# Second feed-forward: half of gate and value as seven products of sums in place of eight, down units between column blocks

### What does this kernel compute?

```python
h2 = rms_norm_2(x, g_ffn[i])                                   # x is 256 tokens x 2048
x = x + (jax.nn.silu(h2 @ w_gate[i]) * (h2 @ w_up[i])) @ w_down[i]
# w_gate, w_up: 2048 x 5632;  w_down: 5632 x 2048;  all float32
```

### Which lines change?

In column blocks 1 to 10 of the second feed-forward, the first half of the contraction (units 0 and 1 of gate and of value, 1024 of 2048 rows) is computed in another way. The two token halves and the two blocks of 512 rows make four quarters of the activations (a11, a12, a21, a22); the four weight blocks are B11 (gate 0), B12 (value 0), B21 (gate 1), B22 (value 1). The eight quarter products of 12 matmuls become seven (p1 to p7) of sums: four sums of activations are formed and split once (`token_sums`), and four sums of weights are formed by VectorE in each block (`form1` to `form4`), in place in the raw buffers. Each of the seven operands is split into `w_hi` and `w_lo` as a unit of its own. Three intermediate results, p1, p1+p6 and p1+p6+p7, are read in turn out of one PSUM bank by ScalarE, as is p5 from another, and added to the finished sums by VectorE (`gate_out`, `pair_out`); silu then acts on the gate in SBUF. Units 2 and 3 of gate and value and the down units stay whole products, loaded into four further buffers (`one_raw`).

A block is now 15 units in the order of `STEPS2`: two down units stand between the quarter products and two behind the value units. Down results go to the two halves of `aux` in PSUM. The evictions `gate_out` and `pair_out` stand on VectorE ahead of the remainders of later units. The first loop round and the last are written out, so the loop has 8 rounds. Block 0, and the four down units of the last block, are computed as before. In the embedding stage that follows, the load of `p` and its transposition come later than before.

The diff, cut to its core:

```diff
-        gate_tok, val_tok = view(5248, M, N), view(6272, M, N)
+        gate_tok, val_tok = view(4096, M, N), view(5120, M, N)
+        one_raw = [view(6144 + KU * N * c, KU * N) for c in range(4)]
+        quad = view(6144, 2 * KU, T)
+        sums = view(8192, 4, N)
+        gate_junk = view(4096, N)
         up_tok = [view(10752, M, N), view(11776, M, N)]
...
+        PAIRS2 = FS - 1
+        ROUNDS2 = PAIRS2 - 2
+        R2 = F2 + 8
+        T2 = R2 + 15 * (ROUNDS2 + 1)
+        units += [None] * (T2 + 19 - F2)
...
+        B11, B12, B21, B22 = range(4)
+        QUARTER = [("gate", 0), ("value", 0), ("gate", 1), ("value", 1)]
+        STEPS2 = ["p5", "p1", ("gate", 2), "p6", ("gate", 3), "p7", ("down", 0), "p2", ("down", 1), "p4", "p3",
+                  ("value", 2), ("value", 3), ("down", 2), ("down", 3)]
+        TAIL2 = STEPS2 + [("last", n) for n in range(NG)]
+        PART_OF = {"p1": B11, "p7": B11, "p5": B12, "p6": B12, "p4": B12, "p2": B21, "p3": B22}
+        FORM_OF = {"p5": 1, "p6": 2, "p7": 3, "p4": 4}
+        ones_of = lambda steps: [n for n, x in enumerate(steps) if not isinstance(x, str)]
+        ONES2, ONES2_TAIL = ones_of(STEPS2), ones_of(TAIL2)
...
+            def load_round2(i, before):
+                lo_before = [R2 - 15 + s + 1 for s in ONES2[4:]] if before else [F2] * 4
+                for c, s in enumerate(ONES2):
+                    kind, q = STEPS2[s]
+                    freed = lo_before[c] if c < 4 else R2 + ONES2[c - 4] + 1
+                    load_one(c, kind, q, i if kind == "down" else i + 1, times(i, 15, freed))
+                    if c == 5:
+                        load_quarter(B11, i + 2, times(i, 15, R2 + STEPS2.index("p7") + 1))
+                for k, name in ((B12, "p4"), (B21, "p4"), (B22, "p3")):
+                    load_quarter(k, i + 2, times(i, 15, R2 + STEPS2.index(name) + 1))
...
+            def split_part(i, u, part, form):
+                if form:
+                    act.wait_ge(form_done, times(i, 4, form))
+                else:
+                    act.wait_ge(raw_in[quarter_slot(part)], quarter_count(i, part))
+                act.wait_ge(unit_used, times(i, 15, u - SPL + 1))
+                act.activation(w_hi[:, u % SPL, :], raw[:, quarter_slot(part), :], ACT.Copy).then_inc(hi_done, 1)
+            def split_one(i, u, c):
+                act.wait_ge(one_in[c % 4], times(i, 32, 16 * (c // 4 + 1)))
+                act.wait_ge(unit_used, times(i, 15, u - SPL + 1))
+                act.activation(w_hi[:, u % SPL, :], one_raw[c % 4], ACT.Copy).then_inc(hi_done, 1)
...
+            def read_part(i, step_at, dst, bank, m, after_turn):
+                act.wait_ge(unit_used, times(i, 15, R2 + step_at + 1))
+                if after_turn:
+                    act.wait_ge(f_turned, times(i, 1, 1))
+                else:
+                    act.wait_ge(val_done, times(i, 1, 1))
+                act.activation(dst, bank, ACT.Copy, scale=r_col[:, m:m + 1]).then_inc(part_read, 1)
+            def gate_act(i):
+                act.wait_ge(gate_done, times(i, 2, 2))
+                act.wait_ge(part_read, times(i, 4, 4))
+                step(ACT.Silu, gate_tok, gate_tok, gate_acted)
...
+                def between(i, j):
+                    if j == 0:
+                        read_part(i, at("p1"), gate_tok[:, 0, :], both, 0, False)
+                    if j == 2:
+                        f_split(1, i)
+                        read_part(i, at("p6"), val_tok[:, 0, :], both, 0, True)
+                    if j == 4:
+                        read_part(i, at("p5"), val_tok[:, 1, :], cross, 1, True)
+                    if j == 7:
+                        read_part(i, at("p7"), gate_tok[:, 1, :], both, 1, False)
+                    if j == 9:
+                        gate_act(i)
+                def round2(i):
+                    for j in range(15):
+                        if j + SPL < 15:
+                            split2(i, j + SPL)
+                        else:
+                            split2(i + 1, j + SPL - 15)
+                        between(i, j)
...
+            def remainder_from(i, u, src):
+                v.wait_ge(hi_done, times(i, 15, u + 1))
+                v.tensor_tensor(w_lo[:, u % SPL, :], src, w_hi[:, u % SPL, :], ALU.subtract).then_inc(lo_done, 1)
...
+            def form(i, dst, a, b, n, after_lo, fresh):
+                if fresh is not None:
+                    for k in fresh:
+                        v.wait_ge(raw_in[quarter_slot(k)], quarter_count(i, k))
+                if after_lo is not None:
+                    v.wait_ge(lo_done, times(i, 15, after_lo + 1))
+                if n > 1:
+                    v.wait_ge(form_done, times(i, 4, n - 1))
+                v.tensor_tensor(quarter(dst), quarter(a), quarter(b), ALU.subtract).then_inc(form_done, 1)
+            def form1(i):
+                form(i, B12, B12, B11, 1, None, (B11, B12))
+            def form2(i):
+                form(i, B12, B22, B12, 2, R2 + STEPS2.index("p5"), (B22,))
+            def form3(i):
+                form(i, B11, B12, B11, 3, R2 + STEPS2.index("p1"), None)
+            def form4(i):
+                form(i, B12, B21, B12, 4, R2 + STEPS2.index("p6"), (B21,))
...
+            def token_sums():
+                v.wait_ge(turned, 23)
+                v.wait_ge(unit_used, F2)
+                own.order()
+                at = slice(0, 2 * KU)
+                v.tensor_tensor(quad, act_hi[1][:, at, :].bitcast(F32), act_lo[1][:, at, :].bitcast(F32),
+                                ALU.add).then_inc(vec_step, 1)
+                did()
+                own.order()
+                a11, a12 = quad[:, 0:KU, 0:P], quad[:, KU:2 * KU, 0:P]
+                a21, a22 = quad[:, 0:KU, P:T], quad[:, KU:2 * KU, P:T]
+                s1, s2, s3, s4 = (sums[:, n, :].rearrange("p (k t) -> p k t", k=KU) for n in range(4))
+                for dst, x, y, op in ((s1, a21, a22, ALU.add), (s2, s1, a11, ALU.subtract),
+                                      (s3, a11, a21, ALU.subtract), (s4, a12, s2, ALU.subtract)):
+                    v.tensor_tensor(dst, x, y, op).then_inc(sums_done, 1)
+                    did(sums_done)
+                    own.order()
+            def token_rest():
+                v.wait_ge(sums_hi, 1)
+                own.order()
+                at = slice(KU, 3 * KU)
+                v.tensor_tensor(act_lo[0][:, at, :].rearrange("p k t -> p (k t)"), sums.rearrange("p s n -> p (s n)"),
+                                act_hi[0][:, at, :].rearrange("p k t -> p (k t)"), ALU.subtract).then_inc(sums_lo, 1)
+                did(sums_lo)
...
+            def gate_out(i, after_step, b):
+                v.wait_ge(unit_used, times(i, 15, R2 + after_step + 1))
+                v.wait_ge(part_read, times(i, 4, 4))
+                for m in range(M):
+                    v.scalar_tensor_tensor(gate_tok[:, m, :], acc[:, b, m, :], r_col[:, m:m + 1], gate_tok[:, m, :],
+                                           ALU.mult, ALU.add).then_inc(gate_done, 1)
+            def pair_out(i, after_step, b):
+                v.wait_ge(unit_used, times(i, 15, R2 + after_step + 1))
+                for m in range(M):
+                    v.scalar_tensor_tensor(val_tok[:, m, :], acc[:, 1 - b, m, :], r_col[:, m:m + 1], val_tok[:, m, :],
+                                           ALU.mult, ALU.add).then_inc(pair_done, 1)
+                v.wait_ge(gate_acted, times(i, 1, 1))
+                v.wait_ge(pair_done, times(i, 2, 2))
+                v.tensor_tensor(val_tok, gate_tok, val_tok, ALU.mult).then_inc(val_done, 1)
+            def add_round2(i, after_step, n, src):
+                v.wait_ge(unit_used, times(i, 15, R2 + after_step + 1))
+                if n or not isinstance(i, int) or i:
+                    v.wait_ge(down_added, times(i, 4, n))
+                v.tensor_tensor(xc(n), src, xc(n), ALU.add).then_inc(down_added, 1)
...
+                def between(i, j, ends):
+                    if j == 0:
+                        form3(i)
+                    if j == 2:
+                        f_rest(1, i)
+                    if j == 3:
+                        form4(i)
                     if j == 7:
-                        up_product(gt + 1, 1, ut + 8)
-                    if j >= 8:
-                        add_down(gt + j - 6, gt + j - 6, j - 8, ut + j + 1)
-                    if j == 9:
-                        f_rest(1, last, KU)
-                    remainder(ut + j + SPL)
+                        add_round2(i, at(("down", 0)), 0, low)
+                        add_round2(i, at(("down", 1)), 1, high)
+                    if j == 8:
+                        gate_out(i, at("p4"), b)
+                    if j == 9 and not ends:
+                        form1(i + 1)
+                    if j == 11:
+                        pair_out(i, at(("value", 3)), b)
+                    if j == 12:
```

(256 more changed lines are left out.)

152 lines of the change are left out of this document (109 added, 43 removed).

### What does the profiler show before the change?

The page is one execution under the profiler, slowest core; times in us unless marked ns, Lnnn a source line. Parts: engine busy times, 40 slices in busy tenths (PEclk is TensorE's granted clock), DMA queues, the critical chain, the costliest instruction groups (busy, mean ns, idle before and its releaser), DMA issues.

```text
span 2531.7 us, 30119 instructions
## 1 busy us (share of the span) xinstructions
PE 2522.5 (100%) x12184; PEld 2115.1 (84%) x12184; DVE 1480.7 (58%) x1243; ACT 1108.2 (44%) x1023; POOL 41.0 (2%) x56
## 2 busy tenths in 40 slices
PE   9999999999999999999999999999999999999999
PEld 9988888888888888888888888888888888888887
DVE  5556555556666655667676656555555555555565
ACT  5444444544444444456544443343333333333353
POOL 0000000000000000000000000000000000000000
PEclk9999999999999999999999999999999999999999
DMA  8545465555555555555655455655555555555553
GB/s 268 190 148 172 152 234 183 183 187 193 183 184 189 190 184 193 187 169 187 224 187 193 166 187 187 230 188 184 190 191 189 193 186 195 188 193 187 192 182 120
DMA packets 238101, 476.63 MB, mean 188 GB/s; under 512 B 9974, under 2 KB 10550, under 8 KB 237254
## 3 DMA queue, kind: packets, MB, share of 16 engines
q1 hardware_dynamic: 234390, 460.25, 53.3%
q0 software_dynamic: 3600, 15.25, 1.8%
q10 hardware_dynamic: 32, 0.01, 0.0%
HBM read 471.28 MB, written 4.19 MB: 188 GB/s over the span
## 4 chain that ended last, share of the span: by engine, by line
PE 99%; ACT 0%; DVE 0%; issue 0%; DMA 0%; ACTq 0%; DVEq 0%
PE acc L1527 88%; PE acc L1520 6%; PE aux L1569 1%; PE aux L1768 1%; PE aux L1778 0%; PE acc L1576 0%; PE aux L1637 0%; PE aux L1618 0%; PE aux L1718 0%; PE aux L1610 0%; PE aux L1609 0%; PE aux L1675 0%; PE aux L1708 0%; PE aux L1729 0%; PE aux L1638 0%; PE aux L1701 0%
## 5 line engine op out<-in xcount | busy, mean ns | idle before, releaser
L1527 PE MATMUL acc<-w_hi,act_hi 128*128 128x512 f32 x3292 | 1290.2, 392 | 0.0
L1527 PE MATMUL acc<-w_hi,act_lo 128*128 128x512 f32 x3292 | 1281.9, 389 | 0.0
L1527 PE MATMUL acc<-w_lo,act_hi 128*128 128x512 f32 x3292 | 1281.0, 389 | 0.0
L1527 PEld LDWEIGHTS acc<-w_hi,act_lo 128*128 128x128 f32 x3292 | 617.9, 188 | 129.6
L902 DVE TENSOR_TENSOR w_lo<-raw,w_hi 128x2048 fp32r<-128x2048 f32 x216 | 495.0, 2292 | 393.4 <-ACT w_hi L618 393.4
L1527 PEld LDWEIGHTS acc<-w_hi,act_hi 128*128 128x128 f32 x3292 | 618.1, 188 | 127.9 <-issue 2.6
L1527 PEld LDWEIGHTS acc<-w_lo,act_hi 128*128 128x128 f32 x3292 | 618.3, 188 | 125.6
L618 ACT ACTIVATE w_hi<-raw 128x2048 fp32r<-128x2048 f32 x216 | 414.2, 1918 | 687.6 <-PE acc L1527 687.6
L897 DVE TENSOR_TENSOR w_lo<-raw,w_hi 128x2048 fp32r<-128x2048 f32 (+1 forms) x224 | 502.3, 2244 | 363.3 <-ACT w_hi L612 363.3
L612 ACT ACTIVATE w_hi<-raw 128x2048 fp32r<-128x2048 f32 (+1 forms) x224 | 420.6, 1878 | 652.8 <-PE acc L1527 586.3
L1237 DVE TENSOR_TENSOR mem<-acc,mem 128x1024 f32<-128x1024 f32 x80 | 98.0, 1225 | 114.5 <-PE acc L1527 114.4
(11 more groups left out here) (168 smaller groups left out, 831.2 us busy)
## 6 DMA issues: line engine op xcount, KB each, us to landing
raw<-in_w_in SPq DMA_DIRECT2D x104, 1024.0 KB, 5.1
raw<-in_w_ffn_up SPq DMA_DIRECT2D x88, 1024.0 KB, 4.8
raw<-in_w_ffn_down SPq DMA_DIRECT2D x44, 1024.0 KB, 5.0
raw<-in_w_gate SPq DMA_DIRECT2D x44, 1024.0 KB, 5.0
raw<-in_w_up SPq DMA_DIRECT2D x44, 1024.0 KB, 5.0
raw<-in_w_down SPq DMA_DIRECT2D x44, 1024.0 KB, 5.0
raw<-in_w_ple_gate SPq DMA_DIRECT2D x32, 1024.0 KB, 5.1
raw<-in_w_out SPq DMA_DIRECT2D x16, 1024.0 KB, 5.1
```

The source lines that it names most:

```text
L1527: mm = pe.matmul(acc[:, s, m, 0:width], x[:, k, c], w, start=start and n == 0, stop=stop and n == 2, skip_group_check=True)
```

### How fast was the old version?

| | before |
|---|---|
| time, median of 3 runs | 2533.78 us (2533.27 to 2534.07) |
| time of the profiled execution | 2533.84 us |
| span of the profiled execution | 2531.7 us |
| TensorE matmul (PE) busy | 2522.5 us, 100% |
| VectorE (DVE) busy | 1480.7 us, 58% |
| ScalarE (ACT) busy | 1108.2 us, 44% |
| granted TensorE clock | 1.00 in all of the span |
| chain of waits that ended last | PE 99%, of it 88% in line 1527 |
| HBM read, mean rate | 471.28 MB, 188 GB/s |

### What was expected?

The prediction took TensorE to bound the second feed-forward. From 2533.8 us it took 27.2 us for 120 matmuls and added 2.5 us (first round about 2, written-out ends 0.5): 2509.1 us, range 2505 to 2521.

### Faster or slower?

Run time went down by 0.88%.

The kernel takes 2511.74 us (median of 4 runs, 2511.39 to 2511.88) against 2533.93 us before (4 runs beside it): 22.2 us less, a ratio of 0.9912 (95% interval 0.9900 to 0.9924). The forecast was 2509 us, 2505 to 2521: the time lies in the range, 2.7 us above its centre.

What follows compares the result with a forecast made beforehand.

Steps and rivals of the forecast that it cites:

- the matmuls taken out: Second feed-forward, TensorE: 12 fewer matmuls in each of ten blocks, 120 x 0.2267 = 27.2 us less.
- No wait in the steady rounds: Second feed-forward after its first round: every remainder is ready before TensorE wants it, with VectorE busy 54 of 63.6 us.
- the tightest place: Remainder of value 2, behind two quarter products: split and remainder (4.21 us) have 1.2 us to spare, less the semaphores.
- The forecast's way to a slower kernel: VectorE queues behind evictions waiting for TensorE; four remainders per block 1 us late, 40 us, 2549 us; chance of slower 0.06.
- the first round: p5 must wait once for the eviction of block 0's value: two of 0.75 us and the signals, about 2 us.
- The terms for the ends: The written-out ends of the second feed-forward's loop may add 0.5 us.

### Why was the prediction right, and 2.7 us too low?

**The gain is the matmuls taken out.** The change took 22.2 us off (2533.9 to 2511.7 us), and the cause is 120 matmuls fewer on the engine that sets the end. A round of the second feed-forward fell from 66.2 to 63.5 us; the average of 2.72 us is 12 steps of 0.2267 us, and ten blocks make 27.2 us. With these matmuls put back (the product p1 computed twice in each block, all else of the change kept) the round was 66.2 us again and the kernel took 2536.2 us, 2.3 us more than before the change. The new order of units and evictions gains nothing by itself; whether the shorter round would stand in another order was not tried.

**"No wait in the steady rounds" held, and the tightest place was the one named.** The forecast laid out VectorE's work in order, 54 of 63.6 us, and found the third weight unit of the value (value 2) the tightest, with 1.2 us to spare less the signals. The trace shows 52.4 of 63.5 us, and this (the remainder of value 2 on VectorE, then its first matmul on TensorE):

```profile
2036.80 2.29 DVE L1071 TENSOR_TENSOR w_lo<-mem,w_hi 128x2048 fp32r<-128x2048 f32 x1 [0.64 <-ACT w_hi L713]
```

```profile
2040.08 0.39 PE L1830 MATMUL acc<-w_hi,act_hi 128*128 128x512 f32 x1
```

The remainder is ready at 2036.80 + 2.29 = 2039.09, 0.99 us before it is wanted. Computing that one remainder twice in nine blocks cost 13.9 us (2525.6 us), since TensorE then waited there once a round. The forecast's way to a slower kernel (2549 us), four remainders of each block coming 1 us late from VectorE, is therefore close in kind, though it did not come: 1 us is all that this place has, while VectorE is idle for 11 us of the round.

**The term that was mis-sized is the first round.** The forecast put it at 2 us: p5, the first of the seven products, must once wait until VectorE has evicted block 0's value from PSUM. The wait was 2.68 us, and behind it the granted clock stood at 0.50 (1.2 GHz) for 8 steps, 1.6 us more: 4.3 us in place of 2. The 2 us took the eviction to start when TensorE was done. In the program the second sum of weights stood ahead of it on VectorE, so it began 1.0 us late; with that sum moved behind the eviction the wait was 1.71 us, the clock stayed at 1.00 and the kernel took 2509.0 us. The Trainium skill says that VectorE's queue is strict first-in, first-out ("TensorE: Matmul & The Clock Gate", section "Architectural detail: the array is 16× 32×32, not 1× 128×128"); the trace with the sum moved agrees: VectorE stood idle for 1.14 us ahead of the eviction, and the sum, which had run in just that place before it was moved, did not pass it. The fall of the clock was not in the forecast at all. With 12 unread matmuls in the place of the wait p5 began as late as in the change but at full clock, and the kernel took 2509.1 us.

**The terms for the ends.** The forecast added 0.5 us for the rounds written out; the trace shows no wait of TensorE in them. What the two profiled executions differ by besides is the start of the program, 0.9 us, which lies ahead of all that was changed; over the six traces it varies by 1.5 us. So the 2.7 us are 2.3 from the first round and 0.9 from the start, less the 0.5 that did not come; as far as the traces show, the start is chance, and with one as early as before the miss would have been 1.8 us.

**What stays open** is why the clock falls behind the 2.68 us wait in some executions and not in others. Of the three traces that have this wait, it fell in that of the change and in that with one remainder computed twice, where the first matmul on weights began at 14.43 and 14.11 us, and not in that with p1 computed twice, where it began at 13.07 us; whether the start has to do with it was not tried. The times of the kernel with p1 computed twice lie in two groups, about 2.5 us apart, and the longer ones have a mean granted clock of 0.999 and not 1.000; with one remainder computed twice five runs took 2525.2 to 2526.3 us at 0.999, and one 2523.6 us at 1.000. Both fit a clock that falls in some executions only, but 0.999 is no proof: the kernel with the eviction first has it too, at full clock behind its wait. And 2.5 us is more than the 1.6 us of the slow steps; the start may be the rest, which was not shown.

### What carries over to other kernels?

Where a trace shows the matmul engine without waits, a change that takes matmuls out is worth their count times the step from start to start as long as the other engines keep up (here 120 x 0.2267 = 27.2 us), and a round's length shows whether it was paid. What it costs must be looked for at the seams: the first round, where the order that hides an eviction behind other units is not yet there, and the one unit where the helper engine has the least to spare; that engine's idle share says nothing of it. On an engine that works in order, work that is wanted later belongs behind the eviction that another engine waits for.

### What was not expected of the hardware?

One wait of TensorE of 2.68 us (2.52 us idle by the profile) was followed by 8 steps of 0.425 us, at a granted clock of 0.50, in the trace of the change and by about as many in that of one remainder computed twice, but by full speed in that of p1 computed twice; waits of 1.46 us, nine of them, and one of 1.71 us were all followed by full speed. So a wait can cost more than its length, 1.6 us on 2.7 here, and not each time it comes.
